# A two-layer decoder trunk on one core: the row pitch of hT and the start addresses of three other stationary tiles

**Trace summary.** How to read it: one execution, slowest core, us unless ns; L and a number is a source line. 1 busy time by engine, 2 the same in 40 slices (tenths; PEclk the granted TensorE clock), 3 DMA queues, 4 the chain that set the end, 5 groups by cost and what they waited for, 6 DMA issues and landing times.

```text
span 2250.7 us, 27137 instructions
## 1 busy us (share of the span) xinstructions
PE 2240.2 (100%) x10042; PEld 1846.0 (82%) x10042; DVE 1182.4 (53%) x1288; ACT 1048.8 (47%) x1403; POOL 35.0 (2%) x62
## 2 busy tenths in 40 slices
PE   8999999999999999999999999999999999999999
PEld 7888778888888888888888888888888888888887
DVE  4555455555555555544455565554555555554443
ACT  5555454444444444444455565544444444444333
POOL 1000000000000000000001000000000000000000
PEclk9999999999999999999999999999999999999999
DMA  7555555566666666655655554556666666666665
GB/s 245 176 166 163 165 166 184 185 199 213 199 205 205 203 207 202 206 189 190 192 179 178 163 170 159 166 183 188 206 198 212 200 213 203 205 204 197 195 193 164
DMA packets 233311, 429.60 MB, mean 191 GB/s; under 512 B 18616, under 2 KB 30096, under 8 KB 233232
## 3 DMA queue, kind: packets, MB, share of 16 engines
q1 hardware_dynamic: 232576, 426.95, 60.2%
q0 software_dynamic: 384, 1.05, 0.2%
q10 hardware_dynamic: 272, 0.52, 0.1%
HBM read 414.82 MB, written 2.10 MB: 185 GB/s over the span
## 4 chain that ended last, share of the span: by engine, by line
PE 99%; DMA 0%; DVE 0%; ACT 0%; issue 0%; DVEq 0%; SPq 0%; ACTq 0%
PE acc L471 32%; PE acc L473 32%; PE acc L472 32%; PE tps L482 2%; PE side L545 0%; PE side L694 0%; DMA gain_rows<-in_gla_attn_norm 0%; PE side L532 0%; PE side L520 0%; PE side L556 0%; PE side L692 0%; PE side L717 0%; PE side L716 0%; PE side L715 0%; PE side L574 0%; PE side L576 0%
## 5 line engine op out<-in xcount | busy, mean ns | idle before, releaser
L1096 DVE TENSOR_TENSOR w_lo<-raw,w_hi 128x1024 fp32r<-128x1024 f32 x784 | 957.8, 1224 | 954.2 <-ACT w_hi L775 950.0
L775 ACT ACTIVATE w_hi<-raw 128x1024 fp32r<-128x1024 f32 x784 | 828.7, 1060 | 1077.9 <-PE acc L473 1076.4
L471 PE MATMUL acc<-w_hi,xT 128*128 128x512 f32 x2048 | 805.9, 394 | 0.1
L473 PE MATMUL acc<-w_hi,xT 128*128 128x512 f32 x2048 | 798.4, 390 | 0.0
L472 PE MATMUL acc<-w_lo,xT 128*128 128x512 f32 x2048 | 797.7, 389 | 0.0
L471 PEld LDWEIGHTS acc<-w_hi,xT 128*128 128x128 f32 x2048 | 385.0, 188 | 81.7 <-issue 2.7
L473 PEld LDWEIGHTS acc<-w_hi,xT 128*128 128x128 f32 x2048 | 384.9, 188 | 81.1
L472 PEld LDWEIGHTS acc<-w_lo,xT 128*128 128x128 f32 x2048 | 385.2, 188 | 80.2 <-issue 0.7
L471 PE MATMUL acc<-w_hi,hT 128*128 128x512 f32 x704 | 274.2, 389 | 0.0
L473 PE MATMUL acc<-w_hi,hT 128*128 128x512 f32 x704 | 273.9, 389 | 0.0
L472 PE MATMUL acc<-w_lo,hT 128*128 128x512 f32 x704 | 273.9, 389 | 0.0
(11 more groups left out here) (147 smaller groups left out, 1061.6 us busy)
## 6 DMA issues: line engine op xcount, KB each, us to landing
raw<-in_ffn_w_in SPq DMA_DIRECT2D x352, 512.0 KB, 3.9
raw<-in_ffn_w_out SPq DMA_DIRECT2D x176, 512.0 KB, 4.7
raw<-in_gla_w_in SPq DMA_DIRECT2D x96, 512.0 KB, 3.9
raw<-in_w_kv SPq DMA_DIRECT2D x64, 512.0 KB, 3.6
raw<-in_gla_w_out SPq DMA_DIRECT2D x32, 512.0 KB, 3.7
raw<-in_diff_w_q SPq DMA_DIRECT2D x32, 512.0 KB, 4.3
raw<-in_diff_w_out SPq DMA_DIRECT2D x32, 512.0 KB, 3.7
tok<-scratch SPq DMA_DIRECT2D x352, 32.0 KB, 3.0
```

Source lines behind the costliest of these rows:

```text
L471: nc.tensor.matmul(acc[p][tb][:, :], hi, w_hi[:, slot, j, :], start=(kt + j == 0), stop=False)
L473: last = nc.tensor.matmul(acc[p][tb][:, :], lo, w_hi[:, slot, j, :], start=False, stop=(kt + j == n_kt - 1))
L775: nc.scalar.activation(w_hi[:, slot, :, :], raw[:, slot, :, :], ACT.Copy).then_inc(hi_done, 1)
L1096: nc.vector.tensor_tensor(w_lo[:, slot, :, :], raw[:, slot, :, :], w_hi[:, slot, :, :].bitcast(F32), ALU.subtract).then_inc(lo_done, 1)
```

**Starting point.**

| what | value |
|---|---|
| median of three runs | 2253.04 us |
| the profiled execution, its own time | 2252.52 us |
| its span in the trace | 2250.7 us |
| PE busy | 2240.2 us (100%), granted clock 1.0 |
| PE weight loads busy | 1846.0 us (82%) |
| DVE busy | 1182.4 us (53%) |
| ACT busy | 1048.8 us (47%) |
| HBM, read | 414.82 MB |

**Reference program.**

```python
D_MODEL, SEQ, DEPTH = 2048, 256, 2
D_FF = -(-8 * D_MODEL // (3 * 256)) * 256      # 5632

def swiglu(h, w_in, w_out):
    g, u = jnp.split(h @ w_in, 2, axis=-1)
    return (jax.nn.silu(g) * u) @ w_out

def reference(x, ...):
    for l in range(DEPTH):
        if l < N_A_LAYERS:
            x = x + gla_mixer(rms_norm(x, gla_attn_norm[i]), ...)
        else:
            if l == N_A_LAYERS:
                k_shared, v_shared = shared_kv(x, kv_norm, w_kv, k_norm)
            x = x + diff_attention(rms_norm(x, diff_attn_norm[j]), k_shared, v_shared, ...)
        x = x + swiglu(rms_norm(x, ffn_norm[l]), ffn_w_in[l], ffn_w_out[l])
    return x
```

**Patch.** The rows of `hT` become 264 words long, of which the first 256 are used, so that row n of a part begins 32n bytes further on modulo 512; the low part begins at 384 modulo 512. `g_oT` moves from 64 to 0 modulo 512, `xT_q` and `d_oT` from 128 to 0. Nothing else differs: the same instructions in the same order.

```diff
-            place("gap_g", 64, s1)
+            place("gap_g", 0, s1)
             g_oT = sb("g_oT", [P, 2, KT, S], F32R, s1)
         with ExitStack() as s1:
             place("gap_h", 0, s1)
-            hT = sb("hT", [P, 2, FKT, S], F32R, s1)
+            hT = sb("hT", [P, 2, FKT, S + 8], F32R, s1)
...
-            place("gap_d", 128, s1)
+            place("gap_d", 0, s1)
             with ExitStack() as s2:
                 xT_q = sb("xT_q", [P, 2, KT, S], F32R, s2)
             d_oT = sb("d_oT", [P, 2, KT, S], F32R, s1)
```

**Estimate beforehand.** The prediction took TensorE to bound the kernel throughout, through the interval between weight loads. 11.8 us lost on hT less 6.9 us saved by the three moves made it 4.9 us slower: 2258 us, between 2248 and 2269.

**Effect.** Run time stayed within half a per cent, up by 0.21%.

The changed kernel takes 2257.38 us (median of 19 runs, 2256.3 to 2258.16), the kernel before in the same comparison 2252.58 us (2251.74 to 2253.11). The ratio is 1.0021, 95% interval 1.0015 to 1.0028: 4.8 us slower. The span of the profiled execution is 2255.4 us, and the granted clock is 1.0 as before.

What follows compares the result with a forecast made beforehand.

Steps and rivals of the forecast that it cites:

- TensorE sets the time, so the interval between loads is what counts: Whole kernel: TensorE holds 99% of the last-ending chain, other engines have slack, so only the interval between weight loads counts.
- The three moves save 6.9 us: Weight loads of g_oT, d_oT and xT_q: moved to multiples of 512, 384 loads each save 6.8, 5.2 and 6.0 ns.
- The copies that write hT change their pitch at no cost: Copies that write hT: only their pitch changes and they are off the chain, so no time was added for them.
- hT's rows lose 11.8 us: Weight loads of hT: 1968 of 2112 no longer begin at a multiple of 512, each losing a mean of 6 ns.
- The class to which the prediction gave 0.58: Whole kernel: the outcome slower by over 0.2%, against 0.3 for within 0.2% and 0.12 for faster by over 0.2%.
- The way to the other side: Weight loads: stage or particular offsets matter, not 512; hT's rows cost nothing, moves pay 6 us: 2247 us; no own chance.

**Why the prediction was right.**

**The main cause.** The kernel became 4.8 us slower because the rows of hT, 32 bytes further on each time, begin out of step with the moving operands `w_hi` and `w_lo` (the two parts of the streamed matrix), which begin at multiples of 512. Changing hT's rows alone costs 11.1 us (2246.31 us with the three moves only, 2257.38 us with the rows changed as well): in the trace the 2112 loads from hT follow each other every 231.9 ns and not every 226.6 ns. Moving g_oT, d_oT and xT_q alone saves 6.2 us (2252.49 to 2246.31 us). 11.1 - 6.2 = 4.9 us is the measured loss of 4.8 us, within 0.1 us.

**TensorE sets the time, so the interval between loads is what counts: right.** It holds 99% of the chain that ended last before and after, and 2112 x 5.3 ns = 11.2 us in the trace came out as 11.1 us of the kernel's time.

**The three moves save 6.9 us: right, 0.7 us too much.** The estimate took 6.8, 5.2 and 6.0 ns from each of the 384 loads of g_oT, d_oT and xT_q, from the rows of one of the three matmuls only. The kernel with the moves alone saves 6.2 us. Over the rows of all three matmuls, before and after, load and idle time fall by 2.4, 2.0 and 1.6 us, so xT_q was overrated most.

**The copies that write hT change their pitch at no cost: right.** In the traces before and after, ACT's copies took 25.4 us both times and DVE's 28.4 and 28.5 us, and neither engine has 1% of the chain.

**hT's rows lose 11.8 us: right in size (11.1 us), by a rule that fell.** The prediction took a load to be free when its stationary tile begins at a multiple of 512 and to cost 5 to 7 ns otherwise, whatever the offset, so that 1968 of hT's 2112 loads would pay 6 ns. Three points of that fell:

- With hT at its old pitch begun at 256 the kernel took 2246.32 us, the time of hT at 0. A tensor that begins at 256 loses nothing.
- It isn't the address of the stationary tile but its relation to the moving operand. With hT alone at 64 the kernel took 2259.83 us, 13.5 us more than with the three moves alone; with every operand at 64, 2246.57 us, as with all at 0; with only the moving operands at 64, 2264.55 us (the last two are one run each).
- It doesn't hold load by load. hT is held as a high and a low part, and a high tile is loaded twice for each load of a low one. Of the 44 rows, 6 of the high part and 5 of the low part begin at a multiple of 256: 1408 x 6/44 + 704 x 5/44 = 272 loads. In the trace of the changed kernel the next load follows these after 231.3 ns on average (from the starts of single loads), hardly less than the 231.9 ns of all. By offset modulo 256 the averages run from 229.8 ns (192) to 233.8 ns (160). So a load's own offset doesn't give its cost there, and how the 11.1 us come from the single offsets stays open.

The sum held all the same, in part by luck. In the kernel before, all moving operands began at multiples of 512, so that relation and address were one thing, and the mixed offsets happened to cost 11.1 us / 2112 = 5.3 ns a load where the prediction's mean was 11.8 / 2112 = 5.6 ns. Besides, both its terms, 11.8 and 6.9 us, were 0.7 us too large, so that their difference, 4.9 us, came closer to the measured 4.8 us than either of them. The class to which the prediction gave 0.58, slower by over 0.2%, was met by little: 0.21%, with an interval from 0.15 to 0.28%.

**The way to the other side, that spread rows cost nothing, didn't come about.** It would have needed the difference between the tensors to belong to their stages, or to offsets that hT's new rows seldom have. The second was right in that 512 isn't the unit (256 did as well), but the spread rows paid all the same. With the three tensors moved to 0 in the same stages, their intervals fell to 226.6 ns (g_oT and d_oT) and 228.1 ns (xT_q); hT, moved to 64 in its own stage, rose to (396.3 + 96.3) / 2112 = 233.2 ns. The cost goes with the placement and not with the stage.

**What to carry to other kernels.**

Where TensorE sets the time and each stationary tile serves only one matmul, place stationary and moving operand alike modulo 256 bytes, and give the rows of the stationary tensor a pitch that keeps it so: padding a row by 32 bytes cost 11 us here, and begun at 0 with the old pitch it cost nothing. (With the moving operand at a multiple of 512, a stationary tensor at 64 or 128 paid and one at 0 or 256 didn't; with both at 64 nothing was paid. Other pairs of starts were not run by themselves.) Read such a cost from load plus idle time over the count in the rows of the weight loads, since the load itself keeps its 188 ns. A difference between two addresses in one kernel says nothing yet about which of its operands has to move: change the other one as well before a rule is drawn from it.

**What was not expected of the hardware.**

The time from one weight load to the next depends on where the stationary and the moving operand begin: 226.6 ns for hT when both begin alike modulo 256 (both at 0, the stationary at 256 and the moving at 0, both at 64), 233.2 ns with the stationary at 64 and the moving at 0, and with the two exchanged (396.7 + 86.5) / 2112 = 228.8 ns. That the load and the matmul that runs beside it get in each other's way is a reading of this; no run shows where they would meet. The Trainium skill, "TensorE: Matmul & The Clock Gate", section "Step-by-step: what each phase is for", says that loading the next tile's weights takes no SBUF read bandwidth from the running matmul, as the two have a port each; and "SBUF — State Buffer", section "Who interferes with whom", of the same Trainium skill leaves only the ports that VectorE and GpSimd share as a place of contention. The traces here, where the starts of these two operands make up to 6.6 ns in each load, don't agree with that; by an estimate it would be 62 us if all 9408 loads were to pay it.

In the kernel before, the cost doesn't depend on what DVE and ACT do. These are averages worked out from the starts of single loads in its trace, by which engine was busy the whole time from one load to the next (DMA was not told apart):

```
busy meanwhile          hT (at 0)    g_oT (at 64)
neither DVE nor ACT      226.9 ns      233.4 ns
ACT alone                226.7 ns      233.4 ns
DVE alone                226.8 ns      233.3 ns
both                     226.6 ns      233.3 ns
```

What makes the loads wait isn't settled, nor was the cost of each single offset measured alone: in the changed kernel neighbouring loads come from high and low tiles with different starts (the low part begins 128 bytes off modulo 256), and whether unlike neighbours add to the cost was not run. Averaged by row of hT, rows whose high tile begins at a multiple of 256 still take 229.9 ns from load to load, those with it at 128 modulo 256 as much as 234.9 ns.
